# Meta rows of the prompt's values: three split products stacked in depth as one float32r product

**Trace summary.** How to read it: one execution, slowest core, us unless ns; L and a number is a source line. 1 busy time by engine, 2 the same in 40 slices (tenths; PEclk the granted TensorE clock), 3 DMA queues, 4 the chain that set the end, 5 groups by cost and what they waited for, 6 DMA issues and landing times. The chain is left out here.

```text
span 1214.0 us, 20088 instructions
## 1 busy us (share of the span) xinstructions
PE 1164.2 (96%) x7096; PEld 1019.9 (84%) x7096; DVE 715.1 (59%) x1260; ACT 597.1 (49%) x1006; POOL 87.5 (7%) x91
## 2 busy tenths in 40 slices
PE   8999999999999999999979999898799999999997
PEld 8999989899998999989969899687687788778862
DVE  3335256263552544526444755556898899888955
ACT  3233434433444334443365633313688888888951
POOL 0000000000000000000000000011222222222113
PEclk9999999999999999999989999898799999999999
DMA  6624315243252342522513334733799999999926
GB/s 197 165 76 133 96 54 159 74 113 101 59 164 74 91 119 63 157 81 72 157 46 101 86 89 126 264 125 95 252 371 348 348 345 356 363 358 362 357 77 260
DMA packets 194859, 210.50 MB, mean 173 GB/s; under 512 B 14054, under 2 KB 141543, under 8 KB 194812
## 3 DMA queue, kind: packets, MB, share of 16 engines
q1 hardware_dynamic: 171824, 188.07, 47.8%
q10 hardware_dynamic: 13644, 10.77, 2.8%
q0 software_dynamic: 9344, 11.03, 2.6%
HBM read 200.19 MB, written 32.71 MB: 192 GB/s over the span
## 5 line engine op out<-in xcount | busy, mean ns | idle before, releaser
L344 PE MATMUL bank_u<-x_hi,w_hi 128*128 128x320 f32 (+1 forms) x1024 | 326.6, 319 | 0.4 <-DVE x_lo L763 0.4
L345 PE MATMUL bank_u<-x_lo,w_hi 128*128 128x320 f32 (+1 forms) x1024 | 318.9, 311 | 0.0
L346 PE MATMUL bank_u<-x_hi,w_lo 128*128 128x320 f32 (+1 forms) x1024 | 318.0, 311 | 0.0
L344 PEld LDWEIGHTS bank_u<-x_hi,w_hi 128*128 128x128 f32 x1024 | 192.5, 188 | 8.7 <-issue 7.1
L345 PEld LDWEIGHTS bank_u<-x_lo,w_hi 128*128 128x128 f32 x1024 | 192.9, 188 | 0.0
L346 PEld LDWEIGHTS bank_u<-x_hi,w_lo 128*128 128x128 f32 x1024 | 192.8, 188 | 0.0
L758 DVE TENSOR_TENSOR w_lo<-w_raw,w_hi 128x1024 fp32r<-128x1024 f32 x80 | 97.8, 1222 | 152.6 <-ACT w_hi L543 152.2
L543 ACT CAST w_hi<-w_raw 128x1024 fp32r<-128x1024 f32 x80 | 83.4, 1043 | 47.3 <-issue 30.1
L1457 PE MATMUL banks<-w_hi_space,xT_hi 128*128 128x512 f32 x256 | 103.7, 405 | 3.1 <-issue 2.9
L1459 PE MATMUL banks<-w_hi_space,xT_lo 128*128 128x512 f32 x256 | 100.7, 393 | 0.0
L1458 PE MATMUL banks<-w_lo_space,xT_hi 128*128 128x512 f32 x256 | 100.6, 393 | 0.0
(11 more groups left out here) (277 smaller groups left out, 2162.5 us busy)
## 6 DMA issues: line engine op xcount, KB each, us to landing
w_raw<-in_w_in SPq DMA_DIRECT2D x64, 512.0 KB, 4.1
first_up<-in_w_gate_up SPq DMA_DIRECT2D x16, 2048.0 KB
second_up<-in_w_gate_up SPq DMA_DIRECT2D x16, 2048.0 KB
first_down<-in_w_down SPq DMA_DIRECT2D x16, 1024.0 KB
second_down<-in_w_down SPq DMA_DIRECT2D x16, 1024.0 KB
k_cache<-in_cache_k SPq DMA_DIRECT2D x16, 512.0 KB
v_cache<-in_cache_v SPq DMA_DIRECT2D x16, 512.0 KB
w_raw<-in_w_branch SPq DMA_DIRECT2D x16, 512.0 KB, 4.5
```

Of the source, the lines that this page charges most:

```text
L344: pe.matmul(out, w_hi[:, u % 2, k, :], x_hi[:, k, cols], start=(k == 0), stop=False)
L345: pe.matmul(out, w_hi[:, u % 2, k, :], x_lo[:, k, cols], start=False, stop=False)
L346: last = pe.matmul(out, w_lo[:, u % 2, k, :], x_hi[:, k, cols], start=False, stop=(k == KT - 1))
```

**Timings so far.**

| | before |
|---|---|
| time, median of 3 runs | 1214.24 us (1213.86 to 1217.06) |
| the profiled execution's own time | 1215.83 us |
| span of the profile | 1214.0 us |
| TensorE busy | 1164.2 us (96%) |
| VectorE busy | 715.1 us (59%) |
| ScalarE busy | 597.1 us (49%) |
| mean granted TensorE clock | 0.98 |

**Reference program.**

```python
p = jax.nn.softmax(jnp.where(mask, s, -jnp.inf), axis=-1)
a = p[:, :, 0] - lam * p[:, :, 1]                      # two maps, subtracted
o = jnp.einsum('bhqk,bkhd->bqhd', a.astype(v.dtype), v).astype(jnp.float32)
```

**Modification.** The transposed meta maps are split in a high and a low part, and so are the meta values. Three copies of 32 columns (16 meta rows and 16 others, which a mask sets to zero in the values) are laid at partitions 0, 32 and 64 by three products with the identity in place of one transpose. ScalarE copies all 96 rows as float32r (the high part), VectorE replaces rows 32 to 63 by the low part, and the values get high, high and low likewise. One float32r product of depth 96 then sums all three.

```diff
-mixT_meta = sb("mixT_meta", [META, SEQ])
+mixT_meta = sb("mixT_meta", [96, SEQ], F32R)
+v_meta, meta_mask = sb("v_meta", [96, P], F32R), sb("meta_mask", [P, 1])
...
-        meta_T = [bank_t[0:META, 384:512]] * (QB - 1) + [bank_s[0][0:META, 768:896]]
+        meta_T = [bank_t[0:96, 384:512]] * (QB - 1) + [bank_s[0][0:96, 768:896]]
...
             def prompt_turn(i, b):
-                pe.transpose(meta_T[b], mix[:, b % 2, 0:META], ident).then_inc(s["t_full"], 1)
+                for x in range(3):
+                    last = pe.matmul(meta_T[b][32 * x:32 * (x + 1), :], mix[:, b % 2, 0:32], ident, start=True, stop=True)
+                last.then_inc(s["t_full"], 1)
...
             def prompt_values(i):
                 pe.wait_ge(s["t_free"], fill_t(i, T_PROMPT + QB - 1) + 1)
                 pe.wait_ge(s["o_free"], fill_o(i, O_PROMPT) + 1)
-                pe.matmul(bank_o[:], v_rows[0:META, 5, :], mixT_meta[:], start=True, stop=False)
+                pe.wait_ge(s["v_meta_done"], i)
+                pe.matmul(bank_o[:], v_meta[:], mixT_meta[:], start=True, stop=False)
...
             def turn_rows(i, n):
-                pe.transpose(bank_r[0:META, P:2 * P], src[:, 0:META], ident).then_inc(s["r_full"], 1)
+                if n == 0:
+                    pe.transpose(bank_r[0:META, P:2 * P], src[:, 0:META], ident).then_inc(s["r_full"], 1)
+                else:
+                    for x in range(3):
+                        last = pe.matmul(bank_r[32 * x:32 * (x + 1), P:2 * P], src[:, 0:32], ident, start=True, stop=True)
+                    last.then_inc(s["r_full"], 1)
...
             def take_turned(i, b):
-                act.copy(mixT_meta[:, P * b:P * (b + 1)], meta_T[b]).then_inc(s["t_free"], 1)
+                act.copy(mixT_meta[:, P * b:P * (b + 1)], meta_T[b]).then_inc(s["mix_meta_hi"], 1)
...
+                v.tensor_scalar(meta_mask[:], const[:, C_SIGN:C_SIGN + 1], -1.0, 1.0, ALU.mult, ALU.add)
...
+            def take_v_meta(i):
+                v.wait_ge(s["r_full"], 2 * i + 2)
+                turned = bank_r[0:96, P:2 * P]
+                v.tensor_scalar(v_meta[:], turned, meta_mask[0:96, :], None, ALU.mult)
+                v.drain()
+                v.scalar_tensor_tensor(v_meta[64:96, :], turned[64:96, :], meta_mask[64:96, :], v_meta[64:96, :].bitcast(F32),
+                                       ALU.mult, ALU.subtract).then_inc(s["v_meta_done"], 1)
+
+            def take_turned(i, b):
+                v.wait_ge(s["mix_meta_hi"], 4 * (i - 1) + b + 1)
+                cols = slice(P * b, P * (b + 1))
+                v.tensor_tensor(mixT_meta[32:64, cols], meta_T[b][32:64, :], mixT_meta[32:64, cols].bitcast(F32),
+                                ALU.subtract).then_inc(s["t_free"], 1)
...
                     if attend:
                         if u == 0:
+                            take_v_meta(i - 1)
                             take_cache(i)
...
                         if u == 2:
                             take_rows(i)
+                        if 2 <= u <= 5:
+                            take_turned(i, u - 2)
                         if 1 <= u <= 4:
                             maximum(i, u, keys(u - 1))
```

More of the change, by code:

```diff
@@ L133, in project_and_attend @@
         mix = sb("mix", [P, 2, META + SEQ])
-        mixT, mixT_meta = keep["w_out_raw"][:].rearrange("p a b -> p (a b)").rearrange("p (t q) -> p t q", t=QB), sb("mixT_meta", [META, SEQ])
+        mixT, mixT_meta = keep["w_out_raw"][:].rearrange("p a b -> p (a b)").rearrange("p (t q) -> p t q", t=QB), sb("mixT_meta", [96, SEQ], F32R)
+        v_meta, meta_mask = sb("v_meta", [96, P], F32R), sb("meta_mask", [P, 1])
         o_rows, row_scale = sb("o_rows", [P, 2, P]), sb("row_scale", [P, 2])
@@ L163, in project_and_attend @@
                  "q_maps_ready", "kv_stored", "last_stored", "last_turned", "rows_copied",
-                 "yc_hi_done", "yc_lo_done", "ya_hi_done", "ya_lo_done", "normed", "gate_ready", "merged_done", "merged_hi"]
+                 "yc_hi_done", "yc_lo_done", "ya_hi_done", "ya_lo_done", "normed", "gate_ready", "merged_done", "merged_hi", "mix_meta_hi", "v_meta_done"]
         s = {n: sem("a_" + n) for n in names}
```

**After the run.** Run time stayed within half a per cent, up by 0.38%.

The changed kernel takes 1219.25 us (median, 1217.45 to 1221.76), the kernel before beside it 1214.4 us (1211.07 to 1217.06): a ratio of 1.0038, 95% interval 1.003 to 1.0047, so 4.6 us lost. The profiled execution took 1221.76 us.

A forecast was written before the change was run, and what follows sets the result against it. TensorE was taken to set the time in the attention stage. Trios adding 1.25 us a head less 0.75 saved made 0.5, about 4 us for eight heads, taken as 3 us slower: 1217 us, range 1212 to 1223.

The forecast's parts named there:

- TensorE sets the time in the head turns: Attention stage: TensorE idles hardly at all in head turns, so changes to its stream were to pass to the end.
- the experts' buffers are the link: Behind the attention: the expert stage's buffers come free only behind TensorE's stream, so its changes reach the end.
- The float32r product saves some 0.75 us a head: Product of the meta rows: 1.05 us in float32 was to become about 0.3 in float32r, some 0.75 saved a head.
- a change of type and a wait: At the float32r product: these were to raise about 0.24 us for 512 columns to about 0.3.
- Groups of columns overlap, and a trio costs 0.25 us more than a transpose, 1.25 us a head: Four map blocks and one of values a head: 0.36 us a trio against 0.11 a transpose, 1.25 more a head.
- A changeover in and out of the narrow products is paid by every trio: Around each trio: a row of eight pays it once; exposed in full, 0.45 us a trio, 0.95 a head, 1222 us.
- VectorE's new work is off the path, but for 0.3 us ahead of the last head's values: Maps and weight splits have microseconds of slack; one norm starts some 3 us later; only the last head's values wait 0.3.
- A net of 0.5 us a head, 4 us, of which part hides, so 3 us: Eight head turns: 1.25 us added less 0.75 saved, about 4 us slower, taken as 3.
- The discount for hiding: Part of the changeover was hoped to hide in gaps already there, so about 4 us became 3.

**Why the prediction was right in its sum and wrong in some of its terms.**

The change made the kernel slower by 4.6 us (1.0038, interval 1.003 to 1.0047); 1217 us was forecast, in a range of 1212 to 1223, and 1219.25 us came. A loss of over 0.3%, which this is, had been given a chance of 0.42, a little less than a time within 0.3% (0.48). The main cause is the three narrow products, called a trio below, that replace each small transpose. With one transpose of the first 96 columns in place of each trio, which leaves out the three copies and so the right meta part, the kernel took 1208.85 us, 0.9963 of the kernel before; so the 40 trios cost 9.1 us and turn a gain of 4.5 us into a loss.

The turn of one head, from its meta product to that of the next head, took 76.83 us before and 77.30 after, 0.47 more. It can be divided by kernels that hold a part of the change. The trios alone in the kernel before add 1.19 (78.02). With VectorE's work on the meta values moved behind its copies of the turned cache rows the changed kernel has 76.99, so in that kernel the work costs 0.31 where it stands. What is left for the product is 0.47 - 1.19 - 0.31 = -1.03. That is the difference between the last two kernels (76.99 - 78.02), which hold the same trios; the waits and subtractions that also lie between them cost nothing by themselves (76.83 us with them alone in the kernel before).

- **TensorE sets the time in the head turns, and what its stream gains or loses passes to the end.** Borne out: the experts' first product starts 4.5 us later, about the measured loss. That the experts' buffers are the link was not tested.
- **The float32r product saves some 0.75 us a head.** The mechanism was right and the term too small: 1.03 us by the sum. The product itself went from 1.05 to 0.24 us, and the stretch from the last projection ahead of it to the transposes behind the values from 3.55 us (214.54 to 218.09) to 2.55 (216.16 to 218.71). The prediction gave 0.06 us to a change of type and a wait that did not show, and did not count that the gap ahead of the product gets 0.08 us shorter (214.54 to 214.78 before, 216.16 to 216.32 after) and the row of products behind it 0.11 (215.83 to 218.09, 216.56 to 218.71).
- **Groups of columns overlap, and a trio costs 0.25 us more than a transpose, 1.25 us a head.** The size was right, 0.24 us a trio and 1.19 a head with the trios alone, but in part by luck. The forecast took 0.36 us for the trio and 0.11 for the transpose; that 0.11 runs from the start of the full transpose ahead to the start of the small one (257.71 to 257.82), and from there to the scores behind it the small one took 0.20 (257.82 to 258.02). The trio took 0.35, which is only 0.15 more; the other 0.09 lie ahead of it. The price differs by place, too. Against a transpose of 96 columns it is 0.24 us where scores follow (0.55 us against 0.31); at the fourth block, where float32r projections follow, it is 0.41 us (from the first transpose of the block to the first projection 0.87 us, 285.44 to 286.31, against 0.46, 281.29 to 281.75).
- **A changeover in and out of the narrow products is paid by every trio.** Supported, and in part open. The trio's start stands 0.09 us further from the transpose ahead of it (0.20 instead of 0.11), and that of one full-width float32 product of 96 columns in its place does not, so the way in has a price. A head turn with that product is 76.62 us, so 0.14 us of a trio go with the narrow groups and 0.09 with the second record of a float32 product; the time of the whole kernel with it, 1215.35 us or 1.0015 of the kernel before, divides it the other way (0.07 and 0.16), so the two sizes hold for the head turns alone. The way out differs by place: at the fourth block, with full-width projections behind, the next start came 0.34 us after the trio's (285.97 to 286.31) and 0.14 after the wide product's (285.14 to 285.28); ahead of the scores, products of depth 64, it was 0.35 against 0.31. Whether that is a changeover or three products that don't quite overlap is not shown, as no run has a single narrow product. The Trainium skill, page "TensorEngine Tiling (Array Packing)", section "Tiling Modes", says that changing the tiling mode drains TensorE; the gap of 0.20 us ahead of the trio agrees with that. The same page's section "Restrictions and Gotchas" says that column tiling rules out the transpose mode for float32 input, which would be why the trio is made of products; no run here shows it.
- **VectorE's new work is off the path, but for 0.3 us ahead of the last head's values.** This step failed. It looked at maps, weight splits and the norm, and not at the copies of turned cache rows, which free the bank that TensorE fills next. The two instructions on the meta values stood 0.8 us ahead of such a copy, where only 0.57 us were to spare, and held TensorE's next turning back by 0.27 us (2.06 us instead of 1.79 from turning to turning). That made 0.31 us a head turn. In the kernel before, the same work on 16 rows took 0.68 us, 0.67 were to spare, and a head turn grew by only 0.08: the price is what goes beyond the spare time. In the last turn TensorE's wait for that copy grew from 0.7 to 1.2 us. With VectorE's work and waits alone the kernel before took 1.0031 of its time (1.002 to 1.0041), and with that work behind the copies 1.0003 (0.9991 to 1.0015). The step's other half held: the wait ahead of the last head's values grew from 0.8 to 1.2 us, and the subtractions behind the maps cost nothing clear of that interval.
- **A net of 0.5 us a head, 4 us, of which part hides, so 3 us.** The net came out at 0.47 us, near the forecast, by luck: a product that saved 0.28 us more than forecast met a handover that cost 0.31. The discount for hiding had nothing to rest on: only the values' trio was hidden in part (from the sums of squares to the first turning of cache rows 3.52 us with the trios alone, 3.42 before), and the last turn lost 1.43 us (82.63 to 84.06) instead of 0.5. That last figure is from one profile each, in which the granted clock differs as well (0.88 before and 0.67 after in the 6 us that begin 14 us after the seventh head's key blocks).

What stays open: VectorE's work and waits alone measured 3.8 us, and the traces show 1.6, with profiled executions only 1.5 us apart. In the changed kernel, moving the work gave back 1.5 us, the difference of two ratios whose intervals overlap, where head turns and the last turn together promised 3. That the work stood in the way is shown; how much of the 4.6 us is its part is known only between these numbers.

**What to carry to other kernels.**

A product made cheaper has to be weighed with what prepares its operands: here 1.03 us a head, saved in one product and around it, was more than spent on five small preparations of 0.24 us each. A few narrow products on their own are priced by the stretch from the instruction ahead of them to the one behind, not by a full row of such products, in which the changeover is paid once for many. And when work is added to an engine that has time to spare, look up which of its later instructions free a buffer for the engine that sets the pace: put the new work behind those, or see that it fits into the time that they have to spare.

**What the runs showed of the hardware that was not expected.**

- Three float32 products of 32 columns, side by side in column groups, take 0.35 us to the start of the scores behind them; one float32 product of 96 columns in the full array takes 0.31 in the same place, a transpose 0.20 (258.88 to 259.23, 258.43 to 258.74, 255.36 to 255.56). With projections behind, it is 0.34, 0.14 and 0.02 (285.97 to 286.31, 285.14 to 285.28, 281.73 to 281.75). So what a lone set of narrow products costs depends on what follows it, and in neither place does it beat one product in the full array.
- In the last head's turn TensorE's granted clock differs between profiles in the same stretch. In the 7 us that begin 35 us after the seventh head's key blocks, behind an idle time of 2.2 to 2.5 us in the three kernels named here, it was 0.76 in the profiles of the kernel before and of the changed one, a mix of the levels 2.4 and 1.2 GHz, and 1.00 in that of the changed kernel with the meta values moved behind the copies. Each kernel has one profile, so whether the kernel or the single execution decides is not shown. Busy time by stretch (stretch, its length, busy us and instructions of PE, PEld, DVE, ACT and POOL, granted clock, DMA share, GB/s), before:

```profile
635.00:642.00 7.00, 7.00 (x39) 7.00 (x38) 1.54 (x2) 0.43 (x1) 0.00 (x0) 0.76 0.43 122
```

and with the meta values moved behind the copies:

```profile
636.17:643.17 7.00, 7.00 (x50) 6.99 (x50) 1.74 (x3) 0.68 (x2) 0.00 (x0) 1.00 0.44 124
```

There the last turn took 81.81 us (600.93 to 682.74) instead of 84.06, more than the moved work can give back. So single traces of the last turn don't price a change of 1 us; the head turns, from the second meta product on equal to 0.1 us within a run, do.
